# A two-layer hybrid encoder: level 5 of the inverse in banks 0 and 1, earlier splits of the output blocks, the last feed-forward chunk behind two down blocks, every 4th low part on GpSimd, and a tile taken amid the transposes

**Profile.** The page is one execution under the profiler, slowest core; times in us unless marked ns, Lnnn a source line. Parts: engine busy times, 40 slices in busy tenths (PEclk is TensorE's granted clock), DMA queues, the critical chain, the costliest instruction groups (busy, mean ns, idle before and its releaser), DMA issues.

```text
span 1146.0 us, 19817 instructions; the slowest of 8 cores (1128.8 to 1146.0 us)
## 1 busy us (share of the span) xinstructions
PE 1039.6 (91%) x8384; PEld 801.9 (70%) x8384; DVE 620.2 (54%) x918; ACT 514.2 (45%) x758; POOL 403.2 (35%) x252
## 2 busy tenths in 40 slices
PE   5989988789998999999999999999877878969987
PEld 3767765336666878888888888887666656758876
DVE  4679879744545641121112101247698765668876
ACT  5772466454424432233223222236824543357764
POOL 1613445203203445555555534443435532200000
PEclk9999999989999999999999999999997698988877
DMA  5212211000041322332233232332123320368983
GB/s 173 93 38 74 78 61 47 1 2 2 3 112 37 92 74 94 99 103 92 92 104 99 85 101 86 101 92 89 38 70 97 111 76 3 112 202 270 323 280 100
DMA packets 33655, 109.00 MB, mean 95 GB/s; under 512 B 3744, under 2 KB 5920, under 8 KB 33568
## 3 DMA queue, kind: packets, MB, share of 16 engines
q1 hardware_dynamic: 33568, 107.74, 30.0%
HBM read 107.20 MB, written 0.52 MB: 94 GB/s over the span
## 4 chain that ended last, share of the span: by engine, by line
PE 71%; DVE 13%; ACT 8%; issue 5%; POOL 2%; DMA 1%; DVEq 0%; SPq 0%; ACTq 0%; POOLq 0%
PE banks L2081 15%; PE banks L2083 14%; PE banks L2082 14%; PE banks L2172 5%; PE banks L2054 3%; PE banks L2055 3%; PE banks L2056 3%; PE banks L2435 3%; PE banks L2419 2%; PE banks L2559 2%; PE banks L2455 1%; POOL Wlo L1242 1%; ACT L658 1%; DVE INV_A L1515 1%; DVE banks L1534 1%
## 5 line engine op out<-in xcount | busy, mean ns | idle before, releaser
L1242 POOL TENSOR_TENSOR Wlo<-Wraw,Whi 128x1024 fp32r<-128x1024 f32 (+2 forms) x119 | 278.7, 2344 | 376.1 <-ACT Whi L712 376.1
L2081 PE MATMUL banks<-H_hi,Whi 128*128 128x512 f32 x656 | 263.2, 401 | 27.4 <-DVE Wlo L1392 10.5
L712 ACT ACTIVATE Whi<-Wraw 128x1024 fp32r<-128x1024 f32 (+2 forms) x120 | 123.5, 1030 | 325.7 <-PE banks L2083 315.4
L2083 PE MATMUL banks<-H_hi,Wlo 128*128 128x512 f32 x656 | 258.1, 393 | 0.0
L2082 PE MATMUL banks<-H_lo,Whi 128*128 128x512 f32 x528 | 207.0, 392 | 0.0
L2081 PEld LDWEIGHTS banks<-H_hi,Whi 128*128 128x128 f32 x656 | 124.4, 190 | 61.3 <-issue 16.8
L2083 PEld LDWEIGHTS banks<-H_hi,Wlo 128*128 128x128 f32 x656 | 124.2, 189 | 26.9
L2082 PE MATMUL banks<-A_lo,Whi 128*128 128x512 f32 x304 | 120.3, 396 | 0.0
L2082 PEld LDWEIGHTS banks<-H_lo,Whi 128*128 128x128 f32 x528 | 100.0, 189 | 21.6 <-issue 1.4
L1961 DVE TENSOR_TENSOR banks<-banks,rstd 128x512 f32<-128x512 f32 x22 | 15.4, 700 | 101.7 <-PE banks L2083 101.7
L2083 PE MATMUL banks<-A_hi,Wlo 128*128 128x512 f32 x176 | 69.5, 395 | 0.0
(11 more groups left out here) (323 smaller groups left out, 1947.1 us busy)
## 6 DMA issues: line engine op xcount, KB each, us to landing
Wraw<-w_gu SPq DMA_DIRECT2D x54, 512.0 KB, 3.4
Wraw<-w_in SPq DMA_DIRECT2D x40, 512.0 KB, 3.4
RAW<-w_gu SPq DMA_DIRECT2D x34, 512.0 KB, 6.3
RAW<-w_down SPq DMA_DIRECT2D x18, 512.0 KB, 5.9
Wraw<-w_down SPq DMA_DIRECT2D x16, 448.0 KB, 3.3
Wraw<-w_down SPq DMA_DIRECT2D x12, 512.0 KB, 3.6
Wraw<-w_out SPq DMA_DIRECT2D x10, 512.0 KB, 3.6
RAW<-w_out SPq DMA_DIRECT2D x6, 512.0 KB, 6.2
```

Source lines behind the costliest of these rows:

```text
L712: e.activation(Whi[:, slot, 0:width], Wraw[:, slot, 0:width], ACT.Copy).then_inc(w_hi, 1)
L1242: e.tensor_tensor(Wlo[:, slot, 0:width], Wraw[:, slot, 0:width], Whi[:, slot, 0:width].bitcast(F32), ALU.subtract).then_inc(w_lo, 1)
L2081: e.matmul(out_, w[0], a[0], start=first, stop=False)
L2083: return e.matmul(out_, w[1], a[0], start=False, stop=last)
```

**Old kernel.**

| | us |
|---|---|
| time, median of 3 (lowest to highest) | 1139.87 (1137.49 to 1145.15) |
| the profiled execution's own time | 1148.04 |
| its span on the slowest core (core 4) | 1146.0 |
| spans of the eight cores | 1128.8 to 1146.0 |
| busy: TensorE, VectorE, ScalarE, GpSimd | 1039.6, 620.2, 514.2, 403.2 |
| share of TensorE in the chain that ended last | 71% |

**Task.**

```python
def layer(x):                                   # RMSNorm and weights of this layer
    h = rms_norm(x, norm_attn) @ w_in           # q latent 256, kv latent 128, rotary key 32,
    q_lat, kv_lat, k_rope, qkv, z, a, b = split(h)   # GDN q/k/v 1536, gate z 512, a 16, b 16
    y_mla = mla_mixer(...)                      # 8 heads, bidirectional softmax attention
    y_gdn = gdn_mixer(...)                      # conv of width 3 + SiLU, l2-normalised q and k,
                                                # gated delta rule both ways in chunks of 64
    x = x + concat([y_mla, y_gdn]) @ w_out
    hn = rms_norm(x, norm_ffn)
    return x + (silu(hn @ w_gate) * (hn @ w_up)) @ w_down      # d_ff = 2816
# per chunk: m = strictly lower part of (beta k) k^T * decay; sol = (I + m)^-1 [beta v, beta k exp(gc)]
y = rms_norm(layer(layer(x)), norm_final)
```

**Change tried.** Six edits. (1) Level 5's second product is written to banks 0 and 1 in layer 1, its halves stand on either side of the first head's transposes, and VectorE scales the first head's probabilities ahead of its share of the results. (2) ScalarE's splits 4 and 5 of the output blocks and VectorE's low parts 4 and 5 come before the root of the head norm. (3) The last chunk's transposes follow the first two down blocks. (4) From block 16 on, every 4th low part goes from VectorE to GpSimd. (5) The tile of step 9 (the kv latent) and the copy of the core's own values are taken after the second of direction 1's three transposes. (6) The very first low part of slot 1 goes from GpSimd to VectorE, behind its low parts of x.

```diff
(OWN_X, LAT_Q, LAT_KV, OWN_V, K01_SQUARES, K23_SQUARES, GATE_COPY, DECAYS_0, K01_ROOT, K01_SCALED, TOKEN_COLUMNS, KV_SUM,
- OWN_LATENT, KV_ROOT) = range(W_IN, W_IN + 14)
+ OWN_LATENT, KV_ROOT, TWO_TURNED, LAST_TURNED) = range(W_IN, W_IN + 16)
 PE_BEHIND = ({3: (2,), 4: (3,), 5: (4, 5, 6), 6: (8,), 10: (18,), 12: (9,), 15: (11,), 17: (14,), 18: (16,), 19: (17,)},
...
                17: (16,), 18: (17,), 19: (18,)},
-              {0: (0,), 1: (1,), 2: (OWN_X,), 4: (4, DECAYS_0), 5: (K01_SCALED, 6, 7, 8), 6: (9, 10), 8: (11,), 9: (OWN_V,),
+              {0: (0,), 1: (1,), 2: (OWN_X,), 4: (4, DECAYS_0), 5: (K01_SCALED, 6, 7, 8), 6: (9, 10), 8: (TWO_TURNED,), 9: (OWN_V, LAST_TURNED),
                16: (LAT_Q, LAT_KV)})
...
+POOL_FROM = 16
...
+def low_on_pool(i):
+    return i >= POOL_FROM and i % 4 == 3
...
+def lows_on_pool(i):
+    return sum(low_on_pool(n) for n in range(i + 1))
...
+        def wait_low_1(e, i):
+            if low_on_pool(i):
+                e.wait_ge(w_lo, LAST * BLOCKS + B_OUT + 2 + lows_on_pool(i))
+            else:
+                e.wait_ge(w1_lo, i + 1 - lows_on_pool(i))
...
                 if i >= RAW_SLOTS:
-                    e.wait_ge(w1_lo, i - RAW_SLOTS + 1)
+                    wait_low_1(e, i - RAW_SLOTS)
                 if i < W_OUT:
...
                     rows = quad(p, d)
-                    b = 4 * last_layer
                     e.wait_ge(x5_psum, it * 2 + 2)
                     e.activation(TT[d][rows, :, cols_of(1 - d)],
-                                 psum[rows, b:b + 2, :].rearrange("p b (u c) -> p (b u) c", c=HALF), ACT.Copy,
+                                 psum[rows, 0:2, :].rearrange("p b (u c) -> p (b u) c", c=HALF), ACT.Copy,
                                  scale=-1.0).then_inc(x5_ready, 1)
...
                             own_outputs()
+                    for b in range(B_OUT + AHEAD, B_OUT + AHEAD + 2):
+                        split_1(b)
                     e.wait_ge(head_sum, it * 12 + 9)
...
-            for b in range(B_OUT + AHEAD, B_GU1 + AHEAD):
+            for b in range(B_OUT + AHEAD + 2, B_GU1 + AHEAD):
                 split_1(b)
...
             table(LN_EXP)
-            for i in range(CHUNKS_FF - 2, CHUNKS_FF):
-                act_high(i)
-            for b in range(AHEAD, NF):
+            act_high(CHUNKS_FF - 2)
+            for b in range(AHEAD, AHEAD + 2):
+                split_1(B_DOWN1 + b)
+            act_high(CHUNKS_FF - 1)
+            for b in range(AHEAD + 2, NF):
                 split_1(B_DOWN1 + b)
...
         def _(e):
-            e.wait_ge(w_hi, 2)
-            e.wait_ge(w_lo, 3)
-            e.tensor_tensor(Wlo[:, 1, :], Wraw[:, 1, :], Whi[:, 1, :].bitcast(F32), ALU.subtract).then_inc(w_lo, 1)
             e.wait_ge(const_loaded, 16)
...
                 if last_layer:
+                    for i in range(POOL_FROM, KD + 4 * CHUNKS_FF + NF):
+                        if low_on_pool(i):
+                            e.wait_ge(w_hi, LAST * BLOCKS + B_OUT + i + 1)
+                            e.tensor_tensor(WLO[i % AHEAD], RAW1[i % RAW_SLOTS], WHI[i % AHEAD].bitcast(F32), ALU.subtract)\
+                                .then_inc(w_lo, 1)
                     break
...
                 low_x(0, H_lo[:, k, :], H_hi[:, k, :], k, GAIN[:, 0, k:k + 1])
-                if k == 1:
-                    e.wait_ge(w_hi, 1)
-                    e.tensor_tensor(Wlo[:, 0, :], Wraw[:, 0, :], Whi[:, 0, :].bitcast(F32), ALU.subtract).then_inc(w_lo, 1)
+                if k in (1, KD - 1):
+                    slot = int(k > 1)
+                    e.wait_ge(w_hi, slot + 1)
+                    e.tensor_tensor(Wlo[:, slot, :], Wraw[:, slot, :], Whi[:, slot, :].bitcast(F32), ALU.subtract)\
+                        .then_inc(w_lo, 1)
             for k in range(1, KD):
...
                 def low_1(i):
+                    if low_on_pool(i):
+                        return
...
-                def by_problem(d):
+                def by_problem(d, which=(0, 1, 2)):
...
                     e.wait_ge(kk_ready, it * 8 + 8)
-                    for i, (rows, b) in enumerate(((slice(0, P), 0), (quad(0, 1), 1), (quad(1, 1), 1))):
+                    for i in which:
+                        rows, b = ((slice(0, P), 0), (quad(0, 1), 1), (quad(1, 1), 1))[i]
                         if i:
...
                         by_problem(1)
+                        identity()
+                    elif t == TWO_TURNED:
+                        by_problem(1, (0, 1))
+                    elif t == LAST_TURNED:
+                        by_problem(1, (2,))
                         identity()
...
                     e.tensor_scalar(TT[d][rows, :, cols_of(1 - d)],
-                                    psum[rows, 4:6, :].rearrange("p b (u c) -> p (b u) c", c=HALF), -1.0, None, ALU.mult)\
+                                    psum[rows, 0:2, :].rearrange("p b (u c) -> p (b u) c", c=HALF), -1.0, None, ALU.mult)\
                         .then_inc(x5_ready, 1)
...
                         maximum_own(h)
+                    softmax_own(0)
                     for i in range(2, 4):
                         level5_result(i)
-                    softmax_own(0)
                     maximum_own(2)
...
                     e.tensor_tensor(SQO1[:, :, :], own_o, own_o, ALU.mult).then_inc(head_sq, 1)
-                    low_1(AHEAD - 1)
+                    for i in range(AHEAD - 1, AHEAD + 2):
+                        low_1(i)
                     e.wait_ge(head_rstd, it * 6 + 5)
...
-            for i in range(AHEAD, KD + AHEAD):
+            for i in range(AHEAD + 2, KD + AHEAD):
                 low_1(i)
...
                     act_low(i - 2)
-            for i in range(CHUNKS_FF - 2, CHUNKS_FF):
-                act_low(i)
-            for b in range(AHEAD, NF):
+            act_low(CHUNKS_FF - 2)
+            for b in range(AHEAD, AHEAD + 2):
+                low_1(KD + 4 * CHUNKS_FF + b)
+            act_low(CHUNKS_FF - 1)
+            for b in range(AHEAD + 2, NF):
                 low_1(KD + 4 * CHUNKS_FF + b)
...
-                e.wait_ge(w1_lo, k + 1)
+                wait_low_1(e, k)
                 if k < 4:
...
                                 rows, to = quad(p, 1 - d), quad(p, d)
-                                mm = e.matmul(bank[4 * last_layer + half][to, (u % 16) * HALF:(u % 16 + 1) * HALF], Y5[rows, u, :],
+                                mm = e.matmul(bank[half][to, (u % 16) * HALF:(u % 16 + 1) * HALF], Y5[rows, u, :],
                                               TT[d][rows, u, cols_of(1 - d)], start=True, stop=True)
...
                         scores_own(h)
-                    for half in range(2):
-                        level5_second(half)
-                    e.wait_ge(x5_ready, it * 4 + 4)
+                    level5_second(0)
                     turn_own(0)
+                    level5_second(1)
                     values_own(0)
...
                     e.wait_ge(vt_ready, it * 4 + 5)
+                    e.wait_ge(x5_ready, it * 4 + 4)
                 for n in range(NCH) if last_layer else ():
...
                     b = B_GU1 + 4 * i + q
-                    e.wait_ge(w1_lo, b - B_OUT + 1)
+                    wait_low_1(e, b - B_OUT)
                     for j in range(2):
...
                     act_turned(i - 1)
-            act_turned(CHUNKS_FF - 1)
             for k in range(NF):
-                e.wait_ge(w1_lo, B_DOWN1 - B_OUT + k + 1)
+                if k == 2:
+                    act_turned(CHUNKS_FF - 1)
+                wait_low_1(e, B_DOWN1 - B_OUT + k)
                 e.wait_ge(a1_lo, k // 2 + 1)
```

**Predicted.** The prediction took TensorE as the bound (71% of the chain that ended last), with gains only where it waits: together 12.3 us, less 2 us for the clock, 1139.9 - 10.3 = 1129.6; it predicted 1129 us, between 1121 and 1136.

**Effect.** Run time went down by 1.2%.

The changed kernel took 1130.49 us (median of 4 runs, 1129.75 to 1204.64) against 1141.65 us (median of 4, 1137.49 to 1145.15) for the kernel before. The medians lie 11.2 us (1.0%) apart; the ratio without the run of 1204.64 us is 0.9879, 95% interval 0.9834 to 0.9925.

The account below looks back on a forecast made before the run.

Parts of the forecast that it names:

- the tile amid the transposes: At the transposes, where TensorE stands 5.86 us for VectorE: the tile begins 4.6 us earlier behind two transposes; 3.5 us counted.
- The last chunk: In the last stage, TensorE's 3.0 us wait before the last chunk goes whole, with about 1 us at half clock: 4.0 us.
- GpSimd's low parts: In the last stage they relieve a VectorE for which TensorE does not wait there: 0 us.
- The feared wait of about 1 us at every 4th block: Strongest way to the other side: GpSimd's late low parts make TensorE wait at some 14 blocks, giving 1142 us; no separate chance.
- The start: GpSimd's 2.35 us low part ended a 2.77 us wait; VectorE needs 1.22 us for one: 1.1 us gained.
- Level 5: TensorE's 3.38 us wait for scaled probabilities shrinks, though results (2.5 us) still precede the next maximum: 2.2 us gained.
- The early splits: Of the 4.4 us before output block 4, only the split and low part behind the head's H_lo go: 1.5 us.
- The 2 us taken off for the clock: In the busy last stage TensorE's granted clock is 0.81, so denser work may lose some gain: 2 us deducted.

**Why the prediction came out as it did.**

The time forecast, 1129 us (its sum gave 1129.6), lay 1.5 us from the 1130.5 measured, but by errors that cancelled: one term of 3.5 us brought nothing, 2 us were taken off for a clock that isn't of this stage, and two edits undone together cost more than was counted for them. That is luck.

**The main cause stands.** The kernel became 11.2 us (1.0%) faster because TensorE waits less at places where it had stood idle. With level 5 (its second product in other banks and on either side of the first head's transposes) and the early output splits undone together, cores at full clock took 1129.2 us against the change's 1124.2 and the kernel before's 1132.2; with the last feed-forward chunk put back ahead of the down blocks, 1126.5. (A core at full clock is here one whose mean granted clock in the run was 0.960 or more.) These two are worth 5.0 and 2.3 us; with 1.3 at the start, read from the traces alone, they come to 8.6, against 8.0 gained in all, with errors of 0.7 or so.

**The step that failed: the tile amid the transposes was to bring 3.5 us.** In layer 1 VectorE takes one projection tile and a copy after two of three transposes instead of after all three. The prediction took the end of TensorE's wait for a gain, and said of VectorE in the same breath that its elimination isn't shortened. TensorE did go on 3.3 us earlier after that wait (76.0 for 79.3 us from layer 1's start). But VectorE then goes through the first twelve elimination steps to the tile of step 12, and TensorE now waits for it, 4.32 us, and 2.64 us for the tile after. VectorE's own way there even became longer, 93.9 for 92.5 us from layer 1's start on core 4 of the two profiles: the copy of the values, moved to where GpSimd makes a low part, took 1.68 us instead of 0.42. With the transposes back in one piece the time was the same (1124.2 us on full-clock cores against 1124.2), and the stretch from layer 1's start to the query sums was 1.2 us shorter (120.7 against 121.9). The edit is worth 0 at the end, with an error of about 0.8 us, and costs 1.2 us in its stage.

**The last chunk, forecast 4.0 us, is worth 2.3 in the changed kernel and about 3.4 without GpSimd's low parts.** The forecast was 3.0 us for TensorE's wait ahead of the chunk and 1 for matmuls at half clock behind it. Both were there: the kernel before waited 3.0 us, and on three of the four cores that weren't at 0.81 there the granted clock then fell to 0.50. From the first gate block to the end those three took some 106.6 us, the fourth 105.1. In this stage the change without GpSimd's low parts differs from the kernel before by the moved chunk alone; it took 102.9 us on average over eight cores against 106.3 for those four, 3.4 us less with an error of about 0.5. What was missed is the overlap with GpSimd's parts. Alone they cut the wait from 3.0 to 2.3 us, and beside the moved chunk TensorE waits for them. With GpSimd's parts kept and the chunk put back ahead of the down blocks the stage took 105.8 to 106.0 us on six cores, where the clock fell to 0.50 behind the wait of 2.3 us, and 104.4 on two, where it didn't, against 103.6 with the change.

**GpSimd's low parts, forecast 0, are worth 0 in the whole time** (1124.2 us with and without, with an error of 0.7), but not nothing in the last stage: beside the moved chunk that stage took 103.7 us with them (16 cores) and 102.9 without (8 cores). The feared wait of about 1 us at every 4th block isn't there: TensorE waited for them 0.2 to 1.8 us in all, by core, 0.8 on average. Their other price shows on VectorE. On core 0 between 1045 and 1090 us its low parts beside GpSimd's took 1.58 us instead of 1.22. Groups of VectorE with the change (mean ns of one after the busy us):

```profile
L1433 DVE TENSOR_TENSOR Wlo<-RAW,Whi 128x1024 fp32r<-128x1024 f32 x14 | 21.6, 1579 | 2.9 <-ACT Whi L722 2.9
L1433 DVE TENSOR_TENSOR W2lo<-RAW,W2hi 128x1024 fp32r<-128x1024 f32 x6 | 7.3, 1212 | 0.0
```

and without GpSimd's parts:

```profile
L1433 DVE TENSOR_TENSOR Wlo<-RAW,Whi 128x1024 fp32r<-128x1024 f32 x14 | 16.5, 1217 | 0.0
```

In that stretch VectorE makes sixteen such parts (fourteen of them in the row), which cost it 0.36 us more each, 5.8 us in all. It is spared eight parts of 1.22 us, 9.8 us, so more than half of the relief is lost again. The Trainium skill, "SBUF — State Buffer", section "Who interferes with whom", says that a VectorE instruction with two inputs in SBUF contends with a GpSimd instruction that reads SBUF; by that rule such a low part is held up while GpSimd makes its own, and this trace agrees, with 1.58 us for 1.22.

**Three terms held.** The start, where VectorE makes a first low part in GpSimd's place, was forecast at 1.1 us: the wait fell from 2.77 to 1.25 us, and layer 1 began 1.3 us earlier on average (779.7 for 781.0). No run undid it by itself, so this rests on the traces. Level 5 was forecast at 2.2 us, and the stretch from the first scores to the first delta step became 1.7 shorter (19.05 to 17.3). The early splits were forecast at 1.5 us, and the stretch from the head sums to output block 4 became 1.4 shorter (6.76 to 5.38). Undone together they cost 5.0 us in all: 2.2 and 1.4 in these stretches, some 0.6 between block 4 and the first gate block, and 0.8 that lies in no stretch read and is of the size of the error.

**The 2 us taken off for the clock were wrong in kind.** They were to stand for what denser matmuls lose in a last stage at 0.81. The 0.81 that the profile of before showed in the last stage was not a property of that stage. In that same execution four of the eight cores had 1.00 there, and the 0.81 cost the others some 11.7 us (118 for 106.3), which is most of the 18 us between the two profiled executions on core 4. In the six later profiles, of kernels with and without these edits, 18 cores had a mean clock below 0.960; all had lost their time ahead of layer 1, which they began at 790 us or later instead of 777 to 784, and none had 0.81 in the last stage. Run again, the changed kernel had 31% of its cores' spans below a mean of 0.960, the kernel before 36%. So the clock isn't the cause of the measured gain: in runs in which all eight cores had 0.960 or more, the slowest core needed 1137.96 to 1142.27 us before (6 runs) and 1128.07 to 1131.07 with the change (4 runs, three of them from the first comparison), 10.5 us less on average, and cores at full clock gained 8.0 us on average. Why the slowest core gained some 2.5 us more than the mean core stays open, and so does whether the change plays any part in where the low clock falls: of the kernel before there is only one profile.

**What to carry to other kernels.**

A wait that ends earlier is a gain only up to the next thing that the same releaser must do in order: follow that engine's list to its next product, and see when TensorE and the others reach it. A VectorE instruction that is moved beside a GpSimd one can take longer there, so look up what GpSimd does at the new place. Price two edits that shorten one wait together, not one by one. And before a clock in one profile is made a term of the sum, look at all cores of that execution: a level that half of them don't show can't be laid to the code alone.

**What the runs showed of the hardware.**

The Trainium skill, "TensorE: Matmul & The Clock Gate", section "Seeing it yourself", tells of a peak-current limiter that takes a whole die to 13/16 of 2.4 GHz. The level agrees (13/16 is 0.81), the whole die doesn't: cores 0 and 1 had 1.00 beside cores 2 and 3 at 0.81.

A stand of TensorE isn't always followed by the level of 1.2 GHz. With the last chunk ahead of the down blocks all eight cores of one execution stood 2.3 us at the same place; six then fell to 0.50 and lost 1.5 us by it (105.8 to 106.0 us for the stage), two stayed at 1.00 (104.4). What sets the two apart isn't known.

A copy of 128x512 elements on VectorE took 0.42 us in the kernel before and 1.68 us with the tile amid the transposes, where a low part on GpSimd ran from 853.23 us on. The same instruction took 0.41 us again with the transposes in one piece, where GpSimd had just ended. So moving a VectorE instruction can multiply its own price by four.
